# Per-head offsets of the stick-breaking gates as columns of a constant block

### What is the reference?

```python
def _sb_attend(q, k, v, mask, sb_bias):
    z = jnp.einsum('bqhd,bkhd->bhqk', q, k) * (q.shape[-1] ** -0.5)
    z = z + sb_bias[None, :, None, None]            # one number for each of 8 heads
    log_1m = jnp.where(mask, jax.nn.log_sigmoid(-z), 0.0)
    excl = lax.cumsum(log_1m, axis=3, reverse=True) - log_1m
    a = jnp.where(mask, jnp.exp(jax.nn.log_sigmoid(z) + excl), 0.0)
    return jnp.einsum('bhqk,bkhd->bqhd', a, v)
```

### What does the change do?

The offsets become ten more columns of the block of constants, replicated on the host over the 128 partitions (`offsets`: 8 columns, all rows alike; `offsets_s`: 2 columns, one value for each 32 rows). The three loads and their semaphore are gone, and the negated copies have tiles of their own.

```diff
-                 ("lanes", 3)]
+                 ("lanes", 3), ("offsets", HEADS), ("offsets_s", 2)]
...
-            def load_offsets():
-
-                sp.dma_start(t["zb"][:, 0, :], bass.AP(a["sb_bias"].tensor, a["sb_bias"].offset, [[0, P], [1, HEADS]]))\
-                    .then_inc(offsets_in, 16)
-                for f in range(2):
-                    sp.dma_start(t["zb_s"][:, 0, f:f + 1], bass.AP(a["sb_bias"].tensor, a["sb_bias"].offset + 4 * f,
-                                                                   [[1, 4], [0, 32], [1, 1]])).then_inc(offsets_in, 16)
-
...
-                if c == 1:
-                    load_offsets()
...
             def make_masks():
-                pool.wait_ge(offsets_in, 48)
                 pool.wait_ge(small_in, 32)
                 pool.tensor_copy(t["maskb"][:, :], t["neg_causal"])
                 pool.tensor_copy(t["identb"][:, :], t["ident"])
-                for z in ("zb", "zb_s"):
-                    last = pool.tensor_scalar(t[z][:, 1, :], t[z][:, 0, :], -1.0, None, ALU.mult)
+                for z in ("offsets", "offsets_s"):
+                    last = pool.tensor_scalar(t[f"neg_{z}"][:, :], t[z], -1.0, None, ALU.mult)
                 last.then_inc(masks_made, 1)
...
-                    act.activation(u["take"][:, h, cols], z, ACT.Sigmoid, scale=SCALE, bias=t["zb"][:, 0, head:head + 1])
+                    act.activation(u["take"][:, h, cols], z, ACT.Sigmoid, scale=SCALE, bias=t["offsets"][:, head:head + 1])
...
+        "offsets": np.broadcast_to(sb_bias, (P, HEADS)),
+        "offsets_s": np.stack([np.repeat(sb_bias[0:4], 32), np.repeat(sb_bias[4:8], 32)], axis=1),
```

More of the change, by code:

```diff
@@ L245, in attention_stage @@
     x_loaded = [sem(f"x_loaded{s}") for s in range(NX)]
-    gain_in, small_in, table_in, offsets_in = sem("gain_in"), sem("small_in"), sem("table_in"), sem("offsets_in")
+    gain_in, small_in, table_in = sem("gain_in"), sem("small_in"), sem("table_in")
     x_high, x_split, squared, paired = sem("x_high"), sem("x_split"), sem("squared"), sem("paired")
@@ L934, in gate @@
                     z, head = s_ps[:, h, :], 2 * pp + h
-                    act.activation(u["take"][:, h, cols], z, ACT.Sigmoid, scale=SCALE, bias=t["zb"][:, 0, head:head + 1])
-                    last = act.activation(u["stay"][:, h, cols], z, ACT.Sigmoid, scale=-SCALE, bias=t["zb"][:, 1, head:head + 1])
+                    act.activation(u["take"][:, h, cols], z, ACT.Sigmoid, scale=SCALE, bias=t["offsets"][:, head:head + 1])
+                    last = act.activation(u["stay"][:, h, cols], z, ACT.Sigmoid, scale=-SCALE, bias=t["neg_offsets"][:, head:head + 1])
                 last.then_inc(gates, 1)
@@ L983, in sample_gate @@
                         act.activation(order(u["take_s"][:, f, page * P:(page + 1) * P]), z, ACT.Sigmoid, scale=SCALE,
-                                       bias=t["zb_s"][:, 0, f:f + 1])
+                                       bias=t["offsets_s"][:, f:f + 1])
                         last = act.activation(order(u["stay_s"][:, g % 2, f, 0:P]), z, ACT.Sigmoid, scale=-SCALE,
-                                              bias=t["zb_s"][:, 1, f:f + 1])
+                                              bias=t["neg_offsets_s"][:, f:f + 1])
                 else:
@@ L990, in sample_gate @@
                         z = a_ps[:, at + f * 128:at + f * 128 + TS]
-                        act.activation(u["take_new"][:, f, :], z, ACT.Sigmoid, scale=SCALE, bias=t["zb_s"][:, 0, f:f + 1])
+                        act.activation(u["take_new"][:, f, :], z, ACT.Sigmoid, scale=SCALE, bias=t["offsets_s"][:, f:f + 1])
                         last = act.activation(u["stay_new"][:, f, 0:TS], z, ACT.Sigmoid, scale=-SCALE,
-                                              bias=t["zb_s"][:, 1, f:f + 1])
+                                              bias=t["neg_offsets_s"][:, f:f + 1])
                 last.then_inc(s_gated, 1)
@@ L1699, in decoder_step @@
                 "zero": ([P, 1],), "maskb": ([P, P], BF16), "pad": ([P, SEQ - OWN], BF16), "identb": ([P, P], BF16),
-                "zb": ([P, 2, HEADS],), "zb_s": ([P, 2, 2],)}))
+                "neg_offsets": ([P, HEADS],), "neg_offsets_s": ([P, 2],)}))
             with ExitStack() as early:
@@ L1735, in decoder_step, with shape_constants @@
             dense_stage(nc, cx, a, keep, d, ps)
-def shape_constants():
+def shape_constants(sb_bias):
     import math
@@ L1777, in shape_constants @@
     }
-SHARED = ["cache_sb_k", "cache_sb_v", "rel_bias", "sb_bias"]
+SHARED = ["cache_sb_k", "cache_sb_v", "rel_bias"]
 def kernel(**inputs):
@@ L1788 @@
     shared = {n: given[n] for n in SHARED}
-    shared.update(shape_constants())
+    shared.update(shape_constants(given["sb_bias"].reshape(-1)))
     gains = np.concatenate([given[n].reshape(-1) for n in ("g_attn", "g_out_sb", "g_out_dil", "g_mlp", "g_final")])
```

### What does the profiler show before the change?

The page is one execution under the profiler, slowest core; times in us unless marked ns, Lnnn a source line. Parts: engine busy times, 40 slices in busy tenths (PEclk is TensorE's granted clock), DMA queues, the critical chain, the costliest instruction groups (busy, mean ns, idle before and its releaser), DMA issues. The chain is left out here.

```text
span 526.5 us, 11334 instructions; the slowest of 8 cores (515.0 to 526.5 us)
## 1 busy us (share of the span) xinstructions
PE 476.0 (90%) x4206; PEld 435.9 (83%) x4206; DVE 198.9 (38%) x385; ACT 135.3 (26%) x282; POOL 103.6 (20%) x84
## 2 busy tenths in 40 slices
PE   1559697989999999999989999998989999999995
PEld 1459575878989989888869888897889999999995
DVE  1468677677658527123041222611101322200002
ACT  1264430525343251304222132143331000000001
POOL 1043551322401320432261610300000000000000
PEclk9868997999999999999989999999789999999999
DMA  6573974436382652253958656014999999987001
GB/s 155 146 260 108 232 227 131 159 73 211 91 246 80 196 177 82 86 158 108 252 123 199 183 166 148 19 50 93 334 332 344 340 338 335 333 294 264 1 1 42
DMA packets 29706, 93.69 MB, mean 178 GB/s; under 512 B 7080, under 2 KB 14504, under 8 KB 24744
## 3 DMA queue, kind: packets, MB, share of 16 engines
q1 hardware_dynamic: 23880, 74.92, 46.5%
q0 software_dynamic: 4800, 17.53, 11.4%
q10 hardware_dynamic: 976, 0.53, 0.4%
HBM read 91.39 MB, written 10.16 MB: 193 GB/s over the span
## 5 line engine op out<-in xcount | busy, mean ns | idle before, releaser
L610 PE MATMUL both_acc<-pr_x_parts,pr_w_hi 128*128 128x344 f32 x768 | 191.3, 334 | 4.0 <-DVE at_KT L1193 4.0
L610 PEld LDWEIGHTS both_acc<-pr_x_parts,pr_w_hi 128*128 128x128 f32 x768 | 131.5, 192 | 15.9 <-issue 13.8
L610 PE MATMUL both_acc<-pr_x_parts,pr_w_lo 128*128 128x344 f32 x384 | 123.1, 323 | 0.0
L610 PEld LDWEIGHTS both_acc<-pr_x_parts,pr_w_lo 128*128 128x128 f32 x384 | 73.1, 191 | 0.2
L494 POOL TENSOR_TENSOR pr_w_lo<-pr_w_raw,pr_w_hi 128x1024 fp32r<-128x1024 f32 x15 | 36.7, 2449 | 92.5 <-ACT pr_w_hi L903 92.4
L950 ACT ACTIVATE at_wT<-at_turned 128x512 f32<-128x512 f32 x32 | 19.1, 597 | 78.9 <-PE at_turned L643 78.9
L601 PE MATMUL both_acc<-at_kT,qu_w_query 128*128 128x136 f32 x128 | 21.4, 342 | 12.2 <-DMA qu_w_query<-in_w_in 8.3
L601 PEld LDWEIGHTS both_acc<-at_kT,qu_w_query 128*128 128x128 f32 x128 | 21.1, 251 | 12.8 <-issue 12.6
L1193 DVE TENSOR_TENSOR at_VT<-both_acc,pr_root 128x344 f32<-128x344 f32 x24 | 12.2, 510 | 50.1 <-PE both_acc L610 44.5
L1570 ACT ACTIVATE de_square<-de_x 128x136 f32<-128x136 f32 x8 | 2.1, 308 | 108.9 <-DVE de_x L1582 108.9
L1542 PE MATMUL de_third<-de_h,de_w 128*128 128x136 f32 x256 | 30.0, 279 | 0.0
(11 more groups left out here) (207 smaller groups left out, 647.4 us busy)
## 6 DMA issues: line engine op xcount, KB each, us to landing
de_w<-in_w_rest SPq DMA_DIRECT2D x36, 1024.0 KB, 12.1
pr_w_raw<-in_w_in SPq DMA_DIRECT2D x16, 512.0 KB, 5.9
qu_w_query<-in_w_in SPq DMA_DIRECT2D x8, 512.0 KB, 11.4
at_stay<-by_distance SPq DMA_DIRECT2D x8, 512.0 KB, 9.8
out<-in_win_k SPq DMA_DIRECT2D x8, 510.0 KB, 7.0
out<-in_win_v SPq DMA_DIRECT2D x8, 510.0 KB, 6.6
fi_x<-in_xT SPq DMA_DIRECT2D x8, 344.0 KB, 10.6
at_ring<-in_win_k SPq DMA_DIRECT2D x4, 512.0 KB, 3.6
```

The costliest lines, as they stand in the source:

```text
L610: last = pe.matmul(acc[:, i % 2, 0:BANK], w[:, kc, :], x[:, kc, cols], start=(kc == 0 and part == 0), stop=(kc == KC - 1 and part == 2))
```

### What were the times without the change?

| | |
|---|---|
| time, median of 3 | 525.78 us (521.83 to 525.87) |
| span of the profiled execution, slowest core (core 4) | 526.5 us (cores: 515.0 to 526.5) |
| TensorE busy | 476.0 us, 90% |
| VectorE, ScalarE, GpSimd busy | 198.9, 135.3, 103.6 us |
| DMA | 93.69 MB, 29,706 packets, mean 178 GB/s |

### What was predicted before the run?

TensorE, short of data in the first 50 us, was to save about 7 us of wait and 2 to 3 of slow clock, less 1 to 2 given back: 525.8 - 8 = 518 us, with 510 to 524 in 8 of 10.

### Did it help?

New time over old: 0.9885, so faster.

| | before | after |
|---|---|---|
| time, median of 5 | 525.87 us | 520.24 us |
| ratio of the times, 95% interval | | 0.9885 (0.9837 to 0.9933) |
| span of the profiled execution, slowest core | 526.5 us (core 4) | 517.2 us (core 1) |
| TensorE busy on that core | 476.0 us | 472.2 us |
| DMA packets, mean rate | 29,706, 178 GB/s | 29,298, 181 GB/s |

The kernel is faster by 1.15% by the ratio, and the medians lie 5.6 us apart.

What follows compares the result with a forecast made beforehand.

Steps and rivals of the forecast that it cites:

- a backlog that holds up the query weights: First 50 us: three offset loads hold up every load behind them in the queue, including the third query chunk's weights.
- GpSimd's wait of 12.33 us: First 50 us: GpSimd waits 12.33 us for the last offset load, landed by 26.8 us; read as fitting the backlog.
- a few DMA engines with a backlog: 20 to 24 us: no engine has work, DMA share only 0.63 at 96 GB/s; a few backlogged DMA engines would explain it.
- The time for which a load holds SyncE's queue: First offset transfer, 4 KB, holds SyncE's queue for 2.67 us; read as fitting the backlog.
- the 8.32 us wait: TensorE, after two query chunks, waits until the third's weights land at 28.2 us; about 7 us of it to go.
- the slow clock: TensorE clock after the idleness, 0.50 in 24 to 28 us and 0.71 in 32 to 40; 2 to 3 us saved.
- the sum, 8 us: Wait and clock savings less what is given back: TensorE's long chain starts 8 us earlier, 525.8 - 8 = 518.
- Given back: After the wait, 1 to 2 us lost again to VectorE's splitting of x and to later loads.
- VectorE's splitting of x: 32 to 40 us: VectorE, busy 7.71 of 8 us, may take over as the limit; part of 1 to 2 us.
- Costs nothing to add: Block of constants: ten columns added to rows that are copied anyway cost about nothing.
- a general shortage of bulk loads: Rival: eight cores' bulk loads are themselves short, time stays near 525; within 1% was given 0.28.
- VectorE's work ahead of the keys: Rival: VectorE, at 7.71 of 8 us, sets when keys start, time stays near 525; within 1% given 0.28.

### Why was the prediction right, and where its sum was off?

**The cause was named rightly.** The prediction said that the three loads of the offsets leave a backlog that holds up the query weights. The main cause of the measured gain is that these loads are gone. With all three put back into unused tiles, and only the end of the kernel waiting for them, the first product of the keys, which ends the stretch that the change acts on, went back from a mean of 38.0 us to 45.3 us (41.6 us in a second profile), where the kernel before had 44.5 us, and the cores above a granted clock of 0.95 took 514.3 us against its 514.4 us on the same chip. GpSimd's wait of 12.33 us was no part of it: in that run it made its masks at 14.5 us on the latest core, and TensorE still waited 10.44 us for weights.

**What in the loads costs.** The prediction left that open and spoke of a few DMA engines with a backlog. The runs showed that it is the repeated reading of the same bytes: 384 packets of one repeated row of 32 bytes put the first key product at 41.0 us, 384 packets with rows of their own left it at 38.0 us and the time at 0.9913 (0.9853 to 0.9973) of the kernel before. One repeated row in 128 packets cost nothing. For the two loads of single elements, which alone cost 1.8 us, it isn't separated whether the repetition or the 4 bytes of a packet count. The time for which a load holds SyncE's queue, 2.67 us for the first one, was given as a sign of the backlog; it isn't what costs, since with rows of their own three loads held the queue for 4.9 us in the mean and delayed nothing.

Whether a few DMA engines carry the delay is not settled, as the profile doesn't tell the 16 engines apart. The Trainium skill, page "DMA: Bandwidth & Descriptors", section "Why a DMA increments its semaphore by 16 and not by 1", has the slowest dimension of the access pattern decide over how many DMA engines a transfer is spread. By that rule the loads of elements, with a slowest dimension of 4, run on four engines with 32 packets each. The packet counts agree with the spread: put back alone, the load of rows added 144 packets, 128 and 16 more, and the two loads of elements 264, twice 128 and 4 more. But three loads of the repeated row, 432 packets or three times 128 and 16, delayed the keys by 3.0 us too, and one core then moved only 58 GB/s from 16 to 20 us. So loads that keep to a few engines aren't needed for the delay.

**The wait and the clock.** It said that most of the 8.32 us wait would go, say 7, and 2 to 3 us more with the slow clock. On the core it was read from, core 4, the wait went altogether, four query chunks then took 8.33 us where the pair behind the wait alone had taken 6.62, the clock of 24 to 28 us rose from 0.50 to 0.96 and that of 32 to 40 us from 0.71 to 1.00, and the first key product moved from 49.7 to 37.2 us, by 12.5. That core became 12.9 us faster, from 526.5 to 513.6 us. For this core the sum, 8 us, was too small.

**The step that was mis-sized** is the last one, in which the gain of the slowest core, 8 us, was taken off the time of the kernel. The time is that of the slowest of eight cores, and the delay wasn't the same on all of them: the first key product stood between 39.4 and 49.7 us before. Cores whose first key product had been late by less, 3.8 us on core 1 and 1.8 us on core 0, became 0.8 and 1.3 us faster, and core 1 is now the slowest, at 517.2 us. So the term of 8 us measured 5.6 us, and 518 us came out as 520.24 us. That it came so near is in part luck: the gain of the core was put too low, 8 us for 12.9, and what the other cores would allow was left out, and the two miss in opposite directions.

**Given back.** It expected 1 to 2 us, as VectorE's splitting of x would take over as the limit and what follows has loads of its own to wait for. On core 4 nothing was given back by the end. In the mean of the cores it was 2.1 us: 6.5 us earlier at the first key product, 4.4 us at the end. That VectorE became the limit isn't shown: it is busy for 7.96 of 8 us from 32 to 40 us on core 4, but TensorE is busy for 7.87 of the same 8. On that core the stretch from the first key product to the products for the distance table took 1.5 us longer: TensorE's wait there grew by 0.2 us, from 4.03 to 4.24, and most of the rest came with a lower clock behind it, though ScalarE's wait for x had grown from 4.17 to 5.55 us.

**Costs nothing to add.** The ten columns were to cost nothing, and did: the block of constants lands 5.0 us after its issue on core 4, before 4.5 us, and the masks that need it start 11.9 us earlier than before.

**The rivals**, a general shortage of bulk loads or VectorE's work ahead of the keys, would have left the time at 525 us. On core 4 the same loads ran at 275 GB/s instead of 96 from 20 to 24 us once the small ones were gone, and the keys started 12.5 us earlier with VectorE as busy as before, so neither held there.

### What carries over to other kernels?

Price a small load by what the loads around it lose, not by its bytes: 5 KB in three transfers, whose 384 packets all read within the same 32 bytes, delayed the keys of the latest core by 12.5 us, and with the transfers on another queue TensorE still waited 5.86 us for weights. Give such values a row for each partition on the host, best as columns of a block that is loaded anyway. Before a saving read off the slowest core is taken off the time, read the spans and the same milestone on the other cores: the time can't fall below what they stand at, unless they gain as well.

### What did the runs show of the hardware?

Repeated reading slows the transfers beside it. In the trace's packet records the 384 packets of the repeated row started over 7.2 to 11.7 us on the eight cores, those with rows of their own over 3.0 to 6.2 us. The records give each such packet only some 7 to 9 ns, so a share of DMA time doesn't show the cost; idle DMA engines do. In the windows of the kernel before, core 4 and core 0:

```profile
12.00:24.00 12.00, 7.90 (x48) 7.70 (x47) 7.17 (x20) 4.71 (x13) 2.48 (x5) 0.98 0.56 134
```

```profile
12.00:24.00 12.00, 11.22 (x78) 10.90 (x76) 9.72 (x25) 7.59 (x18) 5.89 (x10) 1.00 0.97 285
```

The same program with the same loads moved 134 GB/s at a share of 0.56 on one core and 285 GB/s at 0.97 on the other. Why the same loads hurt one core and not its neighbour is open.

The Trainium skill, page "DMA: Bandwidth & Descriptors", section "Why small descriptors are slow (HBM only)", puts the loss of small packets down to a fixed overhead on each. Here 384 packets of 32 bytes with rows of their own left the first key product at 38.0 us, where it is without them, so that overhead didn't show in this kernel.

The cost isn't proportional either: 128 repeated packets cost 0 us of the first key product, 384 of them 3 us. Beyond what number it sets in was not tried.
